# A hybrid decoder trunk on eight cores: every weight cast is made by POOL in place of ACT

## The chip, the cores and the metric

The kernel runs on the 8 cores of one Trainium2 chip. Each core runs the same program on its own share of the data: one prompt sequence of 2048 tokens and 16 of the 128 short sample sequences (8 tokens each). The cores don't talk to each other. The metric is the device time in microseconds (us) of the slowest core.

A core has five engines that run their own instruction streams and meet at semaphores: PE (TensorE, matmuls), DVE (VectorE), ACT (ScalarE), POOL (GpSimd) and SP (SyncE, which here only issues DMAs). PE's weight loads are listed apart, as PEld.

## The reference, cut to what matters

One layer of a gated hybrid block is computed for all tokens, and then a final RMSNorm:

```
mod = silu(c) @ w_ada + b_ada            # shift1, scale1, gate1, shift2, scale2, gate2
h = rmsnorm(x) * (1 + scale1) + shift1
z = h @ w_in                             # conf value, conf gate, rnn_x, rnn_gate, two merge gates
A: GLU -> causal depthwise conv (31 taps) -> LayerNorm -> swish -> @ w_conf_out
B: causal depthwise conv (4 taps) -> block gates r, i -> h_t = a_t*h_{t-1} + sqrt(1-a_t^2)*i_t*x_t
   -> * gelu(rnn_gate) -> @ w_rnn_out
x += gate1 * ((sigmoid(mA)*A + sigmoid(mB)*B) @ w_out)
h = rmsnorm(x) * (1 + scale2) + shift2
u = h @ w_up -> causal depthwise conv (3 taps) ; x += gate2 * ((gelu(g)*v) @ w_down)
```

All inputs and weights are float32 in memory. The matmuls take bfloat16, so each weight block has to be converted on the chip after it is loaded.

## The kernel before, in words

Activations lie with channels on the 128 partitions and tokens along the free dimension. The program makes two passes over the tokens; a pass takes 1024 prompt tokens as two tiles of 512, and the first pass has the 128 sample tokens as a third tile besides.

A weight matrix is cut into slabs: 128 output channels by all (or some) input channels, stored so that one slab is one DMA of 128 partitions. A slab has 1024 float32 values per partition for `w_ada`, `w_in`, `w_co`, `w_out` and `w_up`, 640 for `w_ro`, 512 for `w_dn` and 384 for the two recurrent gates `w_rg` and `w_ig`. 448 slabs are used in one execution. Each goes through `wload` (line 377): SP loads it into one of 3 staging buffers `WS`, and a cast writes it as bfloat16 into one of 4 buffers `WB`, from which PE takes its weights. `wget` is called when the program comes to the slab's matmuls; it writes out the loads and casts up to two slabs beyond the one asked for (`PF = 3`).

The program is one list of operations written in Python order. An engine runs its own operations of that list in that order, and before each it waits for the semaphores of what it depends on; an engine that waits holds up everything behind it in its own stream. A cast waits for its load and for PE to have finished with the slab that was four before in `WB`. A load waits for the cast of the slab three before in `WS`. `P.fence()` makes everything behind it wait for the last operation of each engine ahead of it.

The stages of a pass, in order, with the names that the profile shows:

- Front, first pass only: load X (9 DMAs on SP), RMS statistics (ACT `SQ` L511, PE L512), then eight rounds of `adaln` (two `w_ada` slabs a round: PE L468, ACT L470 writes `MOD`, DVE L475) and `norm_chunk` (DVE L524, L492, and L489, L490 for the sample tile), which writes `H`. The sample state `CS` (`CS32` in the code, 1.9 MB) is loaded by a DMA on POOL's queue; POOL then fills `UC` and `CSO` from it (L556, L558, L559).
- Conf branch: `w_in` slabs (PE L414), ACT sigmoid L568, DVE product L569; a 31-tap conv by diagonal matrices that DVE builds (`DG`, L585) and PE applies (L591), with the other 32 `adaln` slabs in between in the first pass; LayerNorm and `w_co`.
- Recurrent branch: `b1` (`w_in` slabs, evacuated by ACT L656 into `RX`), `b2` (4-tap conv on DVE, L671, L674, L677), `b3_p1` (gate slabs, PE L701; ACT tanh L704 and exponentials L707, L709), `b3_sqrt` (ACT L716), `b3_p2` (DVE only: L723, L724, the scan L736, L750). The ten channel blocks go through it in five pairs; the buffers `BT` are two sets, so the tanh of a block waits until DVE's L750 of the block two before. Then `w_ro` and the last `w_in` slabs.
- `w_out` with the residual (DVE L504; L500 and L502 for the sample tile), norm, and the channel-mixing part: `w_up` slabs (ACT L818), 3-tap conv by diagonals (DVE L842 builds, PE L852 applies), `w_dn` slabs (`ffn_down`).
- Final norm (DVE L890) and the output by DMAs on POOL's queue.

POOL's own work before the change is small: clearing and copying the conv halos (L573, L575, L578, L646 to L666, L810 to L828), the `CS` copies, and its DMAs.

Of the kernel before, what the change touches and what calls it, by code (L numbers as in the profile page):

```python
# [8 lines left out]
AF = mybir.ActivationFunctionType  # L9
# [264 lines left out]
def pass_tiles(p):  # L274
    tiles = [CT(0, 0, 512, "p"), CT(1, 512, 512, "p")]
    if p == 0:
        tiles.append(CT(2, TP, NS * TS, "s"))
    return tiles


def build_program(nc, P, wplan, dram):
# [3 lines left out]
    def alloc(name, shape, dt):  # L285
        nb = int(np.prod(shape[1:])) * (4 if dt == F32 else 2)
        nb = (nb + 63) // 64 * 64
        t = nc.alloc_sbuf_tensor_at(name, list(shape), dt, offset=off[0])
        off[0] += nb
        assert off[0] <= 229376, (name, off[0])  # L290
        A[name] = t.ap()
        return A[name]
# [26 lines left out]
    WS = alloc("WS", [128, NWS, 8 * 128], F32)  # L319
    WB = alloc("WB", [128, NWB, 8 * 128], BF16)  # L320
# [56 lines left out]
    def wload(m):  # L377
        key, kc, cast = wplan[m]
        src = dram[key[0]][key[1]] if len(key) == 2 else dram[key[0]][key[1], key[2]]
        ss = m % NWS  # L380
        P.dma("sp", WS[:, ss, 0:kc * 128], src, writes=[("ws", ss)])
        if cast:
            sb = m % NWB
            if (m % 2 == 0 and cast_mode[0] != "pool") or cast_mode[0] == "act":
                P.op("act", lambda e, ss=ss, sb=sb, kc=kc: e.activation(out=WB[:, sb, 0:kc * 128], in_=WS[:, ss, 0:kc * 128], func=AF.Copy),  # L385
                     reads=[("ws", ss)], writes=[("wb", sb)])
            else:
                P.op("pool", lambda e, ss=ss, sb=sb, kc=kc: e.tensor_copy(out=WB[:, sb, 0:kc * 128], in_=WS[:, ss, 0:kc * 128]),
                     reads=[("ws", ss)], writes=[("wb", sb)])

    def wget(key, kc, cast=True):
        if wplan is None:
# [114 lines left out]
    def rms_rstd(ct):  # L507
        b = psum()
        for ch in range(8):
            sq = SQ[:, ch % 2, 0:ct.cn]  # L510
            P.op("act", lambda e, ch=ch, sq=sq: e.activation(out=sq, in_=ct.flat2(X, ch), func=AF.Square), reads=[("X", ch, ct.idx)], writes=[("SQ", ch % 2)])  # L511
            P.op("pe", lambda e, ch=ch, sq=sq: e.matmul(PSB[b][:, 0:ct.cn], lhsT=ONES, rhs=sq, start=(ch == 0), stop=(ch == 7)),  # L512
                 reads=[("SQ", ch % 2), "ONES"], writes=[("ps", b)])
        rs, rk = nextstat()
        P.op("act", lambda e: e.activation(out=rs[:, 0:ct.cn], in_=PSB[b][:, 0:ct.cn], func=AF.Ln, bias=EPSB, scale=1.0 / D),
             reads=[("ps", b), "EPSB"], writes=[rk])
        P.op("act", lambda e: e.activation(out=rs[:, 0:ct.cn], in_=rs[:, 0:ct.cn], func=AF.Exp, scale=-0.5), reads=[rk], writes=[rk])
        return rs, rk


    def norm_chunk(ct, sec_scale, sec_shift, ch, rsk):
        rs, rk = rsk
        tb, tk = nexttb()
        P.op("dve", lambda e: e.tensor_tensor(out=ct.tmp(tb), in0=ct.flat(X, ch), in1=ct.tmp(rs), op=ALU.mult),  # L524
             reads=[("X", ch, ct.idx), rk], writes=[tk])
        affine(ct, ct.flat(H, ch), ct.tmp(tb), sec_scale, sec_shift, ch, [tk], [("H", ch, ct.idx)])
# [7 lines left out]
    hk = lambda k, ct: [("H", k, ct.idx)]  # L534

    pre_rstd = {ct.idx: rms_rstd(ct) for ct in pass_tiles(0)}
    cast_mode[0] = "act"
    for k in range(8):
        adaln(8 + k)
        adaln(k)  # L540
        for ct in pass_tiles(0):
            norm_chunk(ct, 1, 0, k, pre_rstd[ct.idx])
    cast_mode[0] = "act"

    for p in range(NPASS):
        tiles = pass_tiles(p)
# [16 lines left out]
        for ch in range(8):  # L563
            ov = proj(("w_in", ch), 8, hr, hk, tiles)
            og = proj(("w_in", 8 + ch), 8, hr, hk, tiles)
            for (ct, bv), (_, bg) in zip(ov, og):
# [3 lines left out]
                     reads=[("ps", bv), tk], writes=ct.k_w("UC", ch, 30))  # L570
# [5 lines left out]
            else:  # L576
                o, _ = STO["conf_p"]
                P.op("pool", lambda e, ch=ch, o=o: e.tensor_copy(out=ST[:, o + ch * 30:o + (ch + 1) * 30], in_=UC[:, ch, TP:TP + 30]),  # L578
                     reads=[("UC", ch, 2)], writes=[("ST", "conf_p", ch)])
# [3 lines left out]
        for ch in range(8):  # L583
# [3 lines left out]
                 reads=["IDB", "PV"], writes=[("DG", dsl)])  # L587
            for ct in tiles:
                b = psum()
                for j in range(KC):  # L590
                    P.op("pe", lambda e, ch=ch, j=j, dsl=dsl, ct=ct, b=b: e.matmul(PSB[b][:, 0:ct.cn], lhsT=DG[:, dsl, j, :], rhs=ct.halo_r(UC, ch, 30, j),  # L591
                                                                                  start=(j == 0), stop=(j == KC - 1)),
                         reads=[("DG", dsl)] + ct.k_r("UC", ch, 30), writes=[("ps", b)])
                P.op("act", lambda e, ch=ch, ct=ct, b=b: e.activation(out=ct.halo_r(UC, ch, 30, 0), in_=psv(ct, b), func=AF.Identity, bias=pv("bcd", ch), scale=1.0),  # L594
                     reads=[("ps", b), "PV"], writes=ct.k_s("UC", ch))
# [11 lines left out]
        for ti, ct in enumerate(tiles):  # L607
            bs, bq = psum(), psum()
            for ch in range(8):
# [13 lines left out]
                 reads=[("ps", bq), rk], writes=[rk])  # L623
# [4 lines left out]
            for ch in range(8):  # L628
# [5 lines left out]
                     reads=[tk, "PV"], writes=ct.k_s("UC", ch))  # L634
        ar = lambda k, ct: ct.halo_r(UC, k, 30, 0)
        ak = lambda k, ct: ct.k_s("UC", k)
        for f in range(8):
            oy = proj(("w_co", f), 8, ar, ak, tiles)
            for ct, by in oy:
                P.op("dve", lambda e, ct=ct, by=by, f=f: e.tensor_tensor(out=ct.flat(YA, f), in0=psv(ct, by), in1=ct.flat(YA, f), op=ALU.mult),  # L640
                     reads=[("ps", by), ("YA", f, ct.idx)], writes=[("YA", f, ct.idx)])
# [123 lines left out]
        def ensure_b2(upto):  # L765
            while b2n[0] <= min(9, upto):
                b2(b2n[0])
                b2n[0] += 1

        cast_mode[0] = "act"  # L770
        ensure_b1(6)
        ensure_b2(4)
        for m in range(5):
# [6 lines left out]
            b3_p2(j0)  # L780
            b3_p2(j1)
            ensure_b2(j1 + 5)
        cast_mode[0] = "act"
        gr = lambda k, ct: ct.flat2(HG, k)
        gk = lambda k, ct: [("HG", k, ct.idx)]
        for f in range(8):
            oy = proj_multi([(("w_ro", f, 0), 5, 0), (("w_ro", f, 1), 5, 5)], gr, gk, tiles)
            om = proj(("w_in", 44 + f), 8, hr, hk, tiles)
            for (ct, by), (_, bm) in zip(oy, om):
# [4 lines left out]
                     reads=[tk, ("YA", f, ct.idx)], writes=[("YA", f, ct.idx)])  # L794
# [91 lines left out]
        for ct in tiles:  # L886
            rs, rk = rms_rstd(ct)
            for ch in range(8):
                xk = ("X", ch, ct.idx)
                P.op("dve", lambda e, ct=ct, ch=ch, rs=rs: e.scalar_tensor_tensor(out=ct.flat2(X, ch), in0=ct.flat2(X, ch), scalar=pv("gf", ch), in1=ct.tmp2(rs), op0=ALU.mult, op1=ALU.mult),  # L890
                     reads=[xk, rk, "PV"], writes=[xk])
# [164 lines left out]
```

How the kernel before makes its waits and increments, by code:

```python
            def run(ename, eobj):  # L167
                waited = {}
                for o in per_eng[ename]:
                    ws = {}
                    for d in o.deps:
                        s, v = ticket(ops[d])
                        if ws.get(s, 0) < v:
                            ws[s] = v
                    if o.kind == "dma" and o.dval > 16:
                        if ws.get(o.dsem, 0) < o.dval - 16:
                            ws[o.dsem] = o.dval - 16
                    for s, v in ws.items():
                        if waited.get(s, 0) >= v:
                            continue
                        eobj.wait_ge(s, v)
                        waited[s] = v
                    ins = o.fn(eobj)
                    if o.kind == "dma":
                        ins.then_inc(o.dsem, 16)
                    elif o.sig:
                        ins.then_inc(sems[o.eng], 1)
                if ename in dsems:
                    last = {}
                    for o in per_eng[ename]:
                        if o.kind == "dma":
                            last[o.dsem] = o.dval
                    for s, v in last.items():
                        if waited.get(s, 0) < v:
                            eobj.wait_ge(s, v)
```

## Time and profile before

| | |
|---|---|
| Time before, median of 3 runs | 2106.96 us (2106.79 to 2107.61) |
| Profiled execution, span of its slowest core (core 1) | 2119.7 us |
| Spans of the cores 0 to 3 / 4 to 7, medians | 2117.8 / 2104.3 us |
| Granted TensorE clock, the same | 0.895 / 0.901 |
| Busy share: PE / DVE / ACT / POOL | 80% / 43% / 49% / 5% |
| Chain that ended last: PE / DVE / ACT / DMA | 71% / 14% / 6% / 4% |

The profiler's execution has no time of its own besides its spans: the slowest core's span is 12.7 us (0.6%) above the median run, and the spans of cores 4 to 7 are within 3 us of it. Rows are from core 1. A row of the timeline gives the start in us, the duration in us, engine, line, operation and tiles, how many instructions were merged, and in brackets the idle time of the engine ahead of it and what ended it.

### The profile page before, as it was taken

Reading aid. Unit: us, or ns where it says so; the run is one execution under the profiler, and the core shown is the slowest. Engines: PE = TensorE matmul, PEld = TensorE weight load, DVE = VectorE, ACT = ScalarE, POOL = GpSimd, SP = SyncE. Lnnn points to the kernel's source line nnn. Section 1 sums busy time; section 2 is a strip of 40 time slices with the busy share of each in tenths; the row PEclk is TensorE's granted clock in tenths of the full one; section 3 lists DMA queues with packets and bytes.
Section 4 is the critical chain, followed back from the end, with each engine's and each line's share of the span. In section 5 each row is a group of like instructions: output and inputs, shape, how many; then the busy total and the mean of one; then the engine's idle time right before and its main releaser. Section 6 shows DMA issues by size and latency. Waiting matters only on the chain.

```text
span 2119.5 us, 28040 instructions; the slowest of 8 cores (2104.0 to 2119.7 us)
## 1 busy us (share of the span) xinstructions
PE 1703.6 (80%) x8804; PEld 784.7 (37%) x8804; DVE 901.0 (43%) x1426; ACT 1032.1 (49%) x1578; POOL 96.3 (5%) x437
## 2 busy tenths in 40 slices
PE   2589795996369789999993789969844979999993
PEld 0245442443124344445441234424311423444441
DVE  0532113458843534443353433234496342433444
ACT  4533347468643444445543421273775445555542
POOL 2020000000000000000001000000000000000000
PEclk9999997998579789999995799979986988999996
DMA  6734332442124323333235320034312542334433
GB/s 211 213 120 138 119 91 59 120 118 58 41 80 125 92 70 114 106 100 107 84 99 155 113 89 1 4 87 129 107 54 63 140 119 76 119 120 119 118 92 119
DMA packets 71280, 216.77 MB, mean 102 GB/s; under 512 B 7856, under 2 KB 14016, under 8 KB 70752
## 3 DMA queue, kind: packets, MB, share of 16 engines
q1 hardware_dynamic: 67856, 199.26, 32.4%
q0 software_dynamic: 3280, 15.72, 2.1%
q8 instruction: 75, 1.23, 0.2%
q14 instruction: 69, 0.57, 0.1%
HBM read 202.76 MB, written 12.19 MB: 101 GB/s over the span
## 4 chain that ended last, share of the span: by engine, by line
PE 71%; DVE 14%; ACT 6%; issue 4%; DMA 4%; DVEq 0%; SPq 0%; POOL 0%; ACTq 0%; POOLq 0%
PE psb L414 47%; PE psb L591 11%; PE psb L852 6%; PE psb L430 3%; DVE BT L736 2%; DVE GT L524 2%; DVE GT L674 1%; DMA yT<-X 1%; DMA X<-xT 1%; DVE H L492 1%; DVE BT L723 1%; DMA WS<-w_ada 1%; DVE BT L724 1%; PE psb L512 1%; ACT SQ L511 1%
## 5 line engine op out<-in xcount | busy, mean ns | idle before, releaser
L414 PE MATMUL psb<-H,WB 128*128 128x512 bf16 (+1 forms) x4000 | 785.0, 356 | 46.0 <-DVE H L492 18.0
L414 PEld LDWEIGHTS psb<-H,WB 128*128 128x128 bf16 x4000 | 365.8, 99 | 455.9 <-issue 105.6
L385 ACT ACTIVATE WB<-WS 128x1024 bf16<-128x1024 f32 (+3 forms) x448 | 391.4, 890 | 179.0 <-PE psb L414 125.1
L591 PE MATMUL psb<-UC,DG 128*128 128x512 bf16 (+1 forms) x1240 | 242.2, 355 | 23.9 <-DVE DG L585 23.9
L504 DVE SCALAR_TENSOR_TENSOR X<-psb,MOD,X 128x512 f32<-128x512 f32 x224 | 166.1, 750 | 126.9 <-PE psb L414 110.7
L818 ACT ACTIVATE UPB<-psb 128x512 bf16<-128x512 f32 (+1 forms) x240 | 123.4, 533 | 190.4 <-PE psb L414 190.4
L857 DVE SCALAR_TENSOR_TENSOR GV<-psb,PV,FT 128x512 bf16<-128x512 f32 (+1 forms) x120 | 78.1, 669 | 311.8 <-PE psb L852 272.1
L414 PE MATMUL psb<-GV,WB 128*128 128x512 bf16 (+1 forms) x960 | 184.7, 355 | 0.0
L591 PEld LDWEIGHTS psb<-UC,DG 128*128 128x128 bf16 x1240 | 113.2, 98 | 144.2 <-issue 34.0
L852 PE MATMUL psb<-UPB,DG 128*128 128x512 bf16 (+1 forms) x720 | 141.6, 348 | 19.8 <-DVE DG L842 19.8
L512 PE MATMUL psb<-SQ,ONES 128*128 128x512 bf16 (+1 forms) x120 | 55.4, 490 | 100.3 <-ACT SQ L511 99.2
L701 PE MATMUL psb<-RX,WB 128*128 128x512 bf16 (+1 forms) x260 | 69.5, 421 | 73.7 <-ACT WB L385 29.0
L594 ACT ACTIVATE UC<-psb,PV 128x512 bf16<-128x512 f32 (+1 forms) x40 | 25.0, 624 | 209.8 <-PE psb L468 105.4
L414 PEld LDWEIGHTS psb<-GV,WB 128*128 128x128 bf16 x960 | 87.8, 100 | 94.7 <-issue 17.4
L430 PE MATMUL psb<-HG,WB 128*128 128x512 bf16 (+1 forms) x400 | 86.0, 375 | 45.7 <-DVE HG L750 33.4
L855 ACT ACTIVATE FT<-psb,PV 128x512 f32<-128x512 f32 (+1 forms) x120 | 74.5, 623 | 94.9 <-PE psb L852 90.4
L585 DVE TENSOR_TENSOR DG<-IDB,PV 128x3968 bf16<-128x3968 bf16 x16 | 68.5, 4296 | 95.5 <-PE psb L591 57.1
L852 PEld LDWEIGHTS psb<-UPB,DG 128*128 128x128 bf16 x720 | 64.8, 97 | 91.6 <-issue 26.0
L511 ACT ACTIVATE SQ<-X 128x512 bf16<-128x512 f32 (+1 forms) x120 | 62.2, 557 | 71.8 <-DMA X<-xT 36.2
L430 PEld LDWEIGHTS psb<-HG,WB 128*128 128x128 bf16 x400 | 38.1, 103 | 91.2 <-issue 60.3
L674 DVE SCALAR_TENSOR_TENSOR GT<-RX,PV,GT 128x512 f32<-128x512 bf16 (+1 forms) x100 | 67.1, 671 | 10.6
L414 PE MATMUL psb<-UC,WB 128*128 128x512 bf16 (+1 forms) x320 | 65.4, 362 | 7.3 <-ACT UC L633 7.2
(117 smaller groups left out, 1293.7 us busy)
## 6 DMA issues: line engine op xcount, KB each, us to landing
WS<-w_in SPq DMA_DIRECT2D x104, 512.0 KB, 4.2
WS<-w_up SPq DMA_DIRECT2D x96, 512.0 KB, 4.4
WS<-w_ada SPq DMA_DIRECT2D x48, 512.0 KB, 4.6
WS<-w_dn SPq DMA_DIRECT2D x96, 256.0 KB, 2.8
WS<-w_ro SPq DMA_DIRECT2D x32, 320.0 KB, 4.9
X<-xT SPq DMA_DIRECT2D x17, 512.0 KB, 12.9
yT<-X POOLq DMA_DIRECT2D x17, 512.0 KB, 7.4
WS<-w_co SPq DMA_DIRECT2D x16, 512.0 KB, 4.4
```

Source lines behind the costliest of these rows:

```text
L385: P.op("act", lambda e, ss=ss, sb=sb, kc=kc: e.activation(out=WB[:, sb, 0:kc * 128], in_=WS[:, ss, 0:kc * 128], func=AF.Copy), reads=[("ws ...
L414: P.op("pe", lambda e, b=b, k=k, ct=ct, w=w: e.matmul(PSB[b][:, 0:ct.cn], lhsT=w[:, k, :], rhs=rhs_fn(k, ct), start=(k == 0), stop=(k == k ...
L430: e.matmul(PSB[b][:, 0:ct.cn], lhsT=w[:, k, :], rhs=rhs_fn(koff + k, ct), start=first, stop=lastk),
L504: P.op("dve", lambda e: e.scalar_tensor_tensor(out=xv, in0=psv(ct, b), scalar=modp(ct, sec_gate, ch), in1=xv, op0=ALU.mult, op1=ALU.add), ...
L511: P.op("act", lambda e, ch=ch, sq=sq: e.activation(out=sq, in_=ct.flat2(X, ch), func=AF.Square), reads=[("X", ch, ct.idx)], writes=[("SQ", ...
L512: P.op("pe", lambda e, ch=ch, sq=sq: e.matmul(PSB[b][:, 0:ct.cn], lhsT=ONES, rhs=sq, start=(ch == 0), stop=(ch == 7)), reads=[("SQ", ch % ...
L591: P.op("pe", lambda e, ch=ch, j=j, dsl=dsl, ct=ct, b=b: e.matmul(PSB[b][:, 0:ct.cn], lhsT=DG[:, dsl, j, :], rhs=ct.halo_r(UC, ch, 30, j), ...
L674: P.op("dve", lambda e, ct=ct, tap=tap, tb=tb: e.scalar_tensor_tensor(out=ct.tmp(tb), in0=ct.halo_r(RX, j, 3, tap), scalar=pv("wrc", j * 4 ...
L818: P.op("act", lambda e, ct=ct, b=b: e.activation(out=ct.halo_w(UPB, sl, 2), in_=psv(ct, b), func=AF.Copy), reads=[("ps", b)], writes=ct.k_ ...
L852: P.op("pe", lambda e, ct=ct, sl=sl, o3=o3, b=b, tap=tap: e.matmul(PSB[b][:, 0:ct.cn], lhsT=DG3[:, dk, o3 + tap, :], rhs=ct.halo_r(UPB, sl ...
L855: P.op("act", lambda e, ct=ct, fa=fa, bg=bg: e.activation(out=ct.tmp(fa), in_=psv(ct, bg), func=AF.Gelu_apprx_tanh, bias=pv("bfd", cg), sc ...
L857: P.op("dve", lambda e, ct=ct, fa=fa, bv=bv: e.scalar_tensor_tensor(out=ct.flat(GV, gb + i), in0=psv(ct, bv), scalar=pv("bfd", cv), in1=ct ...
```

## The change

The cast in `wload` is now always an instruction of POOL (`tensor_copy`), at the same place in the list of operations, with the same buffers, the same loads and the same waits. The switch that chose between the engines (always "act" before) is gone. The line numbers behind it are smaller by 6 to 11: the cast is L382 after the change and L385 before.

```diff
-            if (m % 2 == 0 and cast_mode[0] != "pool") or cast_mode[0] == "act":
-                P.op("act", lambda e, ss=ss, sb=sb, kc=kc: e.activation(out=WB[:, sb, 0:kc * 128], in_=WS[:, ss, 0:kc * 128], func=AF.Copy),
-                     reads=[("ws", ss)], writes=[("wb", sb)])
-            else:
-                P.op("pool", lambda e, ss=ss, sb=sb, kc=kc: e.tensor_copy(out=WB[:, sb, 0:kc * 128], in_=WS[:, ss, 0:kc * 128]),
-                     reads=[("ws", ss)], writes=[("wb", sb)])
+            P.op("pool", lambda e, ss=ss, sb=sb, kc=kc: e.tensor_copy(out=WB[:, sb, 0:kc * 128], in_=WS[:, ss, 0:kc * 128]),
+                 reads=[("ws", ss)], writes=[("wb", sb)])
```

The first place is POOL's stream at the front of the program, where the sample state `CS` is loaded and copied; `UC` and `CSO` are what it is copied into. Before:

```order
L451 MEMSET HCAR 128x10
L452 MEMSET EPSB 128x1
L107 DMA CS_74<-cs_in 128x3840
L556 MEMSET UC 128x30
L558 CAST UC<-CS_74 128x16x30
L559 COPY CSO<-CS_74 128x16x22
```

And after the change, the same place:

```order
L445 MEMSET HCAR 128x10
L446 MEMSET EPSB 128x1
L382 CAST WB<-WS 128x1024 x18
L107 DMA CS_74<-cs_in 128x3840
L548 MEMSET UC 128x30
L550 CAST UC<-CS_74 128x16x30
L551 COPY CSO<-CS_74 128x16x22
```

Eighteen casts (the 16 `w_ada` slabs of the front and the first two of `w_in`) now stand ahead of the load of `CS`. The three rows behind the load come eight times, and only then the next two casts. So the load of `CS` is issued later than before, and the casts of the third and fourth `w_in` slab come behind its copies.

The second place is the start of the recurrent branch's gates in the first pass. ACT's stream before, from the first block of the first pair to the casts of the second pair's first gate:

```order
L385 ACTIVATE WB<-WS 128x384 x2
L704 ACTIVATE BT_78<-psb,HB 128x512 x2
...
L707 ACTIVATE BT_80<-BT_78,CNEG 128x1152
L709 ACTIVATE BT_81<-BT_78,CNEG 128x1152
L385 ACTIVATE WB<-WS 128x1024 x2
L704 ACTIVATE BT_82<-psb,HB 128x512 x2
...
L716 ACTIVATE BT_85<-BT_85 128x1152
L385 ACTIVATE WB<-WS 128x1024
L656 ACTIVATE RX<-psb 128x512 x2
```

POOL's stream after the change, from the same place to the last gate (L653 and L655 are the halo copies, L661 and L663 before, which wait for ACT's evacuation of `b1`):

```order
L382 CAST WB<-WS 128x384 x3
L382 CAST WB<-WS 128x1024 x3
L653 CAST ST<-RX 128x48
...
L382 CAST WB<-WS 128x1024
L382 CAST WB<-WS 128x384
...
L382 CAST WB<-WS 128x384 x3
L382 CAST WB<-WS 128x1024 x2
L382 CAST WB<-WS 128x384
...
L382 CAST WB<-WS 128x384 x11
```

The casts have left ACT's stream, where they stood between the exponentials and the next tanh, and stand in POOL's, with only the halo copies between them. Behind the first halo copies shown there are 3 casts of 1024 and 16 of 384 values per partition up to the last gate.

## Rows read from the trace of the kernel before

**Rows 1.** Cores: us from first to last instruction, mean granted TensorE clock.
```profile
core 1: 2119.7 us, clock 0.895
```

**Rows 2.** Windows: length; PE, PEld, DVE, ACT, POOL busy; clock, DMA share, GB/s.
```profile
464.00:606.00 142.00, 71.77 (x321) 30.44 (x318) 104.42 (x166) 104.80 (x151) 2.13 (x6) 0.71 0.22 64
...
752.00:1101.00 349.00, 338.20 (x2041) 172.80 (x2040) 138.33 (x279) 175.29 (x302) 26.93 (x190) 0.98 0.34 98
```

**Rows 3.** Waits: who waited for whom, us in total, times, longest us.
```profile
PE psb L701 <- ACT WB L385: 29.1, 10, 11.4
PE psb L468 <- ACT WB L385: 28.8, 16, 3.4
```

**Rows 4.** Costliest groups: ACT's casts, all forms together; busy us, mean ns.
```profile
L385 ACT ACTIVATE WB<-WS 128x1024 bf16<-128x1024 f32 (+3 forms) x448 | 391.4, 890 | 179.0 <-PE psb L414 125.1
```

**Rows 5.** Groups by form: POOL's casts from float32 to bfloat16, busy us and mean ns.
```profile
L558 POOL CAST UC<-CS 128x480 bf16<-128x480 f32 x8 | 4.7, 585 | 20.0 <-DMA CS<-cs_in 20.0
...
L813 POOL CAST UPB<-ST 128x32 bf16<-128x32 f32 x48 | 10.2, 213 | 0.4
```

**Rows 6.** One line's instructions: ns min/median/max of a POOL copy.
```profile
L573 POOL CAST CSO<-UC x8: 293/294/4217, 93.9 to 148.2; 128x128 f32<-128x128 bf16 x8
```

**Rows 7.** Timeline of the second pass, one scan and one halo copy.
```profile
1528.81 2.35 DVE L736 TENSOR_TENSOR_SCAN BT<-BT,HCAR,BT 128x1024 f32<-128x1024 f32 x1
1529.04 2.10 POOL L666 CAST ST<-RX 128x3 f32<-128x3 bf16 x1 [21.79 <-ACT RX L656]
```

**Rows 8.** DMA issues: engine, count, KB each, median us from issue to landing.
```profile
CS<-cs_in POOLq DMA_DIRECT2D x1, 1920.0 KB, 20.5
```

**Rows 9.** Two stretches of 5 us at the front, columns as in Rows 2.
```profile
25.00:30.00 5.00, 1.17 (x2) 0.21 (x2) 0.00 (x0) 1.90 (x3) 4.23 (x13) 1.00 0.99 313
...
35.00:40.00 5.00, 3.58 (x7) 0.62 (x6) 0.00 (x0) 3.56 (x7) 0.00 (x0) 1.00 0.01 4
```

**Rows 10.** Timeline of the front: first casts, two rounds of the norm, first projection.
```profile
45.18 2.94 ACT L385 ACTIVATE WB<-WS 128x1024 bf16<-128x1024 f32 x3
...
48.38 0.24 DVE L475 TENSOR_SCALAR MOD<-MOD,PV 128x17 f32<-128x17 f32 x1 [34.70 <-ACT MOD L470]
...
64.36 0.23 DVE L475 TENSOR_SCALAR MOD<-MOD,PV 128x17 f32<-128x17 f32 x1 [0.53 <-ACT MOD L470]
...
68.81 0.24 DVE L475 TENSOR_SCALAR MOD<-MOD,PV 128x17 f32<-128x17 f32 x1 [0.53 <-ACT MOD L470]
...
83.92 16.29 PE L414 MATMUL psb<-H,WB 128*128 128x512 bf16 x90 [0.76 <-DVE H L492]
...
93.91 0.29 POOL L573 CAST CSO<-UC 128x128 f32<-128x128 bf16 x1 [60.07 <-DVE UC L569]
```

**Rows 11.** Timeline of the gates in the first pass, first pair to DVE's first block.
```profile
464.38 0.94 ACT L385 ACTIVATE WB<-WS 128x384 bf16<-128x384 f32 x2
465.21 2.95 ACT L704 ACTIVATE BT<-psb,HB 128x512 f32<-128x512 f32 x6
...
471.97 1.99 ACT L385 ACTIVATE WB<-WS 128x1024 bf16<-128x1024 f32 x2
...
481.84 1.36 DVE L723 SCALAR_TENSOR_TENSOR BT<-BT,BT 128x1152 f32<-128x1152 f32 x1 [26.42 <-ACT BT L716]
```

**Rows 12.** The stretches from DVE's first to its fourth pair, both passes; columns as in Rows 2.
```profile
481.80:569.10 87.30, 45.56 (x213) 19.47 (x212) 78.05 (x127) 66.25 (x99) 2.13 (x6) 0.73 0.18 50
...
1526.10:1597.60 71.50, 36.95 (x141) 13.66 (x139) 64.30 (x77) 60.04 (x81) 2.58 (x3) 0.80 0.21 61
```

**Rows 13.** Timeline: the last pair in the first pass, DVE's fourth in the second.
```profile
583.87 1.38 ACT L385 ACTIVATE WB<-WS 128x640 bf16<-128x640 f32 x2
...
593.29 1.36 DVE L723 SCALAR_TENSOR_TENSOR BT<-BT,BT 128x1152 f32<-128x1152 f32 x1 [8.14 <-ACT BT L716]
...
1597.52 1.23 DVE L723 SCALAR_TENSOR_TENSOR BT<-BT,BT 128x1024 f32<-128x1024 f32 x1 [1.35 <-ACT BT L716]
```

**Rows 14.** Waits of PE for DVE's diagonals in the first pass's channel mixing.
```profile
PE psb L852 <- DVE DG L842: 10.8, 6, 2.0
```

More of the change, by code:

```diff
@@ L370, in st @@
         return ST[:, o:o + w]
-    cast_mode = ["act"]
     wreq = []
@@ L536, in build_program @@
     pre_rstd = {ct.idx: rms_rstd(ct) for ct in pass_tiles(0)}
-    cast_mode[0] = "act"
     for k in range(8):
@@ L542, in build_program @@
             norm_chunk(ct, 1, 0, k, pre_rstd[ct.idx])
-    cast_mode[0] = "act"
     for p in range(NPASS):
@@ L768, in ensure_b2 @@
                 b2n[0] += 1
-        cast_mode[0] = "act"
         ensure_b1(6)
@@ L782, in build_program @@
             ensure_b2(j1 + 5)
-        cast_mode[0] = "act"
         gr = lambda k, ct: ct.flat2(HG, k)
```

## The prediction, made before the changed kernel ran

> **What bounds the kernel now.** I started with the spans of the cores [rows 1] and then cut core 1's span into stages. The reader should see two kinds of stage in [rows 2]. In channel mixing PE is busy 338.2 of 349 us: there PE is the bound, and ACT, busy 175 us, can lose or gain casts without effect. In the gates of the recurrent branch PE is busy 72 of 142 us, and DVE and ACT 104 and 105 us each, so these two set the pace. The waits then tell what PE misses where it idles: casts on ACT are named for 29.1 us at the gates and 28.8 us at the `adaln` rounds [rows 3]. ACT's casts take 391.4 us in all [rows 4], but only in those two places do they stand where something is waited for. Last I read the timeline of both places.
>
> **What a cast costs on POOL.** The trace of before has no cast of a weight slab on POOL, but it has casts of the same types: 585 ns for 480 values per partition and 213 ns for 32 [rows 5]. That is 372/448 = 0.83 ns a value; extended, 1024 values take 585 + 544 x 0.83 = 1.04 us and 384 values 0.51 us. ACT's mean over all sizes is 0.89 us [rows 4], so POOL is about as fast. 448 casts make some 390 us on an engine that is 5% busy. Where PE works through a slab in 2 to 4 us, casts are hidden behind it, and I cost them at nothing there. Their cover is the buffer of four slabs; if POOL fell more than two slabs behind, PE would wait.
>
> **What POOL and DVE do to each other.** One copy on POOL takes 293 ns at best and once 4217 ns [rows 6]. In the second pass a halo copy of 3 values starts 0.23 us into a scan of DVE and ends when the scan ends, after 2.10 us [rows 7]. So a POOL instruction that reads the on-chip memory stands still while such a DVE instruction runs. Whether a DVE instruction stands still behind a POOL cast can't be read here, because POOL's copies are short. Its price lies between nothing and the whole cast, 1.04 or 0.51 us, less the gap that DVE leaves anyway: (87.30 - 78.05) / 126 = 0.07 us [rows 12]. I take the upper end, since the hold is seen in the other direction and these are the same two engines. The Trainium skill (SBUF — State Buffer, Who interferes with whom) says that whichever starts first holds a shared pair of ports for its whole instruction, when DVE has two inputs there or runs a two-port mode. The trace agrees for POOL as the loser; no row shows DVE as the loser. By that rule the sum is the one below; by what rows alone prove, it would be that of the second case.
>
> **The front.** Two things move. First, the load of `CS` (1920 KB, landing after 20.5 us [rows 8]) no longer runs beside X. At 313 GB/s [rows 9] its 1.97 MB are 6.3 us, and the statistics, which wait for X, end that much earlier. Second, ACT makes three casts, 2.94 us, after the statistics, and until then the loads stand still, 4 GB/s from 35 to 40 us [rows 9, 10]. On POOL these casts run as slabs land. So the norm loop of DVE, which begins at 48.4 us, would begin at 48.4 - 6.3 - 2.9 = 39.2 us. Its round is 68.81 - 64.36 = 4.45 us [rows 10], of which I take 0.3 us off for the cast that leaves ACT's stream there (it is bounded by nothing and the cast's 1 us), so eight rounds take 33 us and PE would start at 72 us in place of 83.9. Against that: 14 casts fall into this loop, and I take that four of five meet DVE in an instruction. Held by 14 x 0.8 x 1.04, DVE loses 12 us, and PE starts at 84 us as before. Then PE needs the third `w_in` slab 10 us after it starts (93.9 - 83.9 [rows 10]), but its cast stands behind `CS` now: cast 18 at about 68 us, the load 12 us beside three slabs (3.5 MB at 0.3 MB a us), eight groups of copies of 1.0 us each, and the cast: 90 us or so. So the third slab starts at about 92 us in either case, and the front comes out at -2 us. With DVE unheld PE could start earlier, but `CS` allows no more than -5; with everything late, +6.
>
> **The gates.** Entry: ACT makes casts of 0.94 and 1.99 us between PE's first results and DVE's first block at 481.84 us [rows 11]. DVE has idled 26.4 us then, so POOL's casts hold nobody. DVE starts 0.6 (the part behind PE's first result) + 2.0 = 2.6 us earlier. From there to the fourth pair DVE is the bound: it is busy 78.05 of 87.30 us in the first pass and 64.30 of 71.50 in the second [rows 12], and the rest are the gaps between its instructions. By the order of POOL's stream, 16 casts of 384 and 3 of 1024 values come in this time, released by PE's progress and not by DVE's. Each waits for DVE's running instruction, takes its turn, and holds the next: 16 x (0.51 - 0.07) + 3 x (1.04 - 0.07) = 7.0 + 2.9 = +9.9 us. Behind that hold in DVE's stream stand `b3_p2` and `b2`, and ACT's tanh waits for L750. In the last pair ACT is late and DVE idles 8.14 us; 1.38 us of casts are on that path [rows 13] and go away. One pass: 9.9 - 2.6 - 1.4 = +5.9 us; in the second DVE had 1.35 us of idle ahead of its fourth pair [rows 13] that takes up as much: +4.5. Both passes: +10 us. Unheld, the gates give -2 x (2.6 + 1.4) = -8 us.
>
> **The rest.** In the norm of the second pass DVE feeds PE, and two casts (third and fourth `w_in` slab) land in it: at most 2 x 1.04 = +2 us. In `w_dn` of the first pass each cast is released when PE ends a slab, just when DVE comes to the residual of the sample tile, which has two such inputs; DVE then comes later to the diagonals for which PE already waits 10.8 us in 6 places [rows 14]. With 0.3 to 0.4 us each, +2 us. Fences, the conv stage and the first half of the conf branch: nothing, because PE has two or more slabs cast ahead there.
>
> **The sum.** -2 + 10 + 2 + 2 = +12 us. These are differences within one profiled execution, whose span of 2119.7 us [rows 1] is 12.7 us above the median run; I add them to the median of the runs, since the cores 4 to 7 of that execution end near it: 2107 + 12 = **2119 us**.
>
> **Rivals.** (1) *POOL's casts hold DVE (the forecast), 2119 us*, alone between 2110 and 2129, as the 30 or so holds at the gates count by half or the front goes to its bad end. (2) *POOL alone waits, and DVE is never held: faster.* Front -5, gates -8, the rest nothing: -13, so 2094 us. For it: no row shows a longer DVE instruction; the scan that a halo copy ran into kept its 2.35 us [rows 7]. Against it: those copies are too short to be felt. It decides from the point where a cast delays DVE by less than about a quarter of its length: then the gates gain, as 4.0 us a pass outweigh 9.9 x 1/4, and the front's -3 to -5 come on top. (3) *Part of the hold cancels the gain: no change.* At a quarter to half of the hold (40%: 9.9 x 0.4 - 4.0 = 0 a pass) the gates are near nothing, the rest +2 and the front -3: 2106 us, within the 0.2% (4.2 us) that a measurement of this kernel can tell from no change. (4) *POOL starves:* DVE's instructions follow each other with gaps of 0.07 us, and a cast might miss several turns. If each of the 19 casts a pass came one scan (2.35 us [rows 7]) late and PE, `b1` and `b2` waited for half of that, a pass would lose 22 us more: 2160 us. Against it: the halo copy got its turn right at the scan's end.
>
> **How the numbers follow.** Chances: (1) 0.60, (2) 0.22, (3) 0.13, (4) 0.05. The forecast is that of (1). The range is 2092 to 2131 us: it takes in (2) with 2 us to spare, (3), and the forecast's own spread with 2 us above it, and leaves out (4) and what lies beyond the bad end of the front together with a full hold. Faster by over 0.2%: (2), 0.22, and a few hundredths of (3): 0.24. Slower by over 0.2%: (1) without its lowest part and (4): 0.63. Same: 0.13.
>
> **What would show it.** Right: in the gates DVE's instructions with two inputs become longer or have gaps of 0.4 to 1 us that end with a cast of POOL; the scan's mean rises above 2.35 us or its period grows; casts on POOL take 1.04 us where DVE is idle and up to 3 us where it is not; DVE's first block comes about 2.6 us sooner after the stage's start. At the front the first projection starts between 72 and 84 us and PE then waits for a cast behind the `CS` copies, or just doesn't. Wrong: DVE's times and gaps in the gates as before (then case 2); PE waiting for POOL's casts in channel mixing; or a cast that takes far longer than 1.04 us beside an idle DVE, which would raise every term.

## The result, and the profile after

The changed kernel took 2112.04 us (median of nine executions) against 2107.28 us for the kernel before, run beside it: a ratio of 1.0023, 95% interval 1.0013 to 1.0032, or 4.8 us more. The prediction had the sign and the range, but named 12 us. Executions in which four cores or more ended late at a lower granted clock are left out of all times here, some in which only two did (0.89 in place of 0.90, some 25 us late) are kept and widen the intervals of runs 3, 5, 6, 11 and 12, and the trace of run 7 is of the first kind and is not read.

Spans of the cores of the changed kernel, in us, and their clock; the profiled execution of before had [rows 1]:

```profile
core 4: 2111.3 us, clock 0.898
core 5: 2104.6 us, clock 0.900
```

The two kernels give DVE the same 1426 instructions in the same order, so the n-th one can be compared. The table below gives, worked out from the traces, when some of them start: the median over cores 4 to 7 of before (whose other die ended later, [rows 1]), and how much earlier (-) or later (+) they start in the changed kernel and in runs 4, 2 and 3 told further down (medians over eight cores). Each column is one execution; stretches in which two kernels do not differ still differ by up to 1.5 us. The first and last "product" of channel mixing is DVE's product for the diagonals.

```
DVE instruction                     before  changed  ahead   gates   feed-
                                      (us)   kernel  only    only    forward only
norm loop of the front, first         48.8    -8.7    -9.0    -0.4    -0.8
conf branch, first product            92.6    -3.3    -3.3    -1.0    -0.2
conf branch, last product            148.1    -2.5    -2.4    -1.0    -0.2
conf output, first product           379.1    -5.4    -4.5    -0.8    +0.4
gates, first block                   482.1    -8.7    -7.9    -0.9    +0.4
gates, fourth pair                   569.3    -4.8    -8.2    +3.7    +0.4
gates, last pair                     593.5    -2.9    -8.2    +5.6    +0.4
channel mixing, first product        750.6    -3.3    -8.8    +5.6    +0.4
channel mixing, last product        1095.3    +0.4    -8.9    +5.3    +1.5
second pass: conf output, first     1422.1    +0.3   -10.6    +5.1    +1.1
gates, first block                  1518.0    -2.4   -13.7    +5.3    +1.0
gates, fourth pair                  1589.3    +1.2   -13.9    +8.6    +2.1
channel mixing, first product       1744.0    +3.0   -12.4   +10.3    +3.5
last instruction but the output     2085.8    +4.1   -11.1   +11.5    +4.8
```

In the changed kernel (second column) the lead is 8.7 us when DVE starts on the gates, 2.9 us at their last pair, and nothing after the first pass of channel mixing. It is won ahead of the gates and lost in the gates and in channel mixing.

**The casts on POOL.** Costliest groups by form on core 4: count, then busy us and mean ns; they answer to [rows 4, 5].

```profile
L382 POOL CAST WB<-WS 128x1024 bf16<-128x1024 f32 x280 | 315.9, 1135 | 607.4 <-PE psb L408 322.6 <-PE psb L424 69.3 <-PE psb L462 57.9
L382 POOL CAST WB<-WS 128x512 bf16<-128x512 f32 x96 | 57.6, 610 | 58.2 <-PE psb L408 54.9 <-DMA WS<-w_dn 2.4
L382 POOL CAST WB<-WS 128x384 bf16<-128x384 f32 x40 | 35.9, 910 | 69.8 <-PE psb L693 61.0 <-PE psb L408 5.9 <-DMA WS<-w_rg 1.9
```

The 512 form at 610 ns is what [rows 5] extended to; the 1024 form was forecast at 1.04 us and takes 1.135 us on average, waits included. The 384 form takes 910 ns on average where 0.50 us is its time alone: these are the gate slabs, which wait for DVE. What PE now waits for, in place of [rows 3] (us in total, times, longest):

```profile
PE psb L462 <- POOL WB L382: 19.7, 12, 3.0
PE psb L693 <- POOL WB L382: 6.9, 2, 5.0
```

**The gates.** Windows of core 4 from DVE's first to its fourth pair, both passes; columns as in [rows 2], to be held against [rows 12]:

```profile
472.00:563.00 91.00, 43.54 (x191) 17.98 (x190) 82.07 (x126) 57.04 (x81) 20.29 (x25) 0.68 0.19 55
1519.40:1594.80 75.40, 35.11 (x125) 12.76 (x124) 68.17 (x77) 51.11 (x63) 22.91 (x23) 0.74 0.23 67
```

DVE's busy time (third group) grew from 78.05 to 82.07 us and from 64.30 to 68.17 us, the stretches from 87.3 to 91.0 and from 71.5 to 75.4. So the loss is all in DVE's instructions, which became longer: 4 us a pass, where 9.9 us were forecast. Three places of core 5's timeline (start, length in us) show how:

```profile
478.00 1.58 POOL L382 CAST WB<-WS 128x1024 bf16<-128x1024 f32 x2
478.15 1.01 DVE L725 TENSOR_TENSOR FX<-BT,ST 128x16 f32<-128x16 f32 x1
...
488.25 0.17 DVE L725 TENSOR_TENSOR FX<-BT,ST 128x16 f32<-128x16 f32 x1
...
488.72 3.48 POOL L382 CAST WB<-WS 128x1024 bf16<-128x1024 f32 x2 [0.54 <-PE psb L693]
488.84 3.05 DVE L728 TENSOR_TENSOR_SCAN BT<-BT,HCAR,BT 128x1024 f32<-128x1024 f32 x1
...
521.87 2.35 DVE L728 TENSOR_TENSOR_SCAN BT<-BT,HCAR,BT 128x1024 f32<-128x1024 f32 x1
522.03 2.49 POOL L382 CAST WB<-WS 128x384 bf16<-128x384 f32 x1 [0.82 <-PE psb L693]
524.33 0.15 DVE L730 COPY HCAR<-BT 128x1 f32<-128x1 f32 x1
```

An instruction of 0.17 us that starts behind a 1024 cast takes 1.01 us; the scan of 2.35 us takes 3.05 us when the cast began first. But when the scan began first (third place), the cast waits, ends 0.30 us after it, and the scan and the copy behind it keep their times. Each holds the other until it has ended. How much DVE loses follows from that. On the eight cores 96 DVE instructions of the first pass's stretch became over 0.1 us longer, and every one of them ended behind a cast: it lost what was left of the cast at its own start, less 0.14 to 0.21 us, which pass beside the cast.

Summed over the 19 casts of this stretch on core 5, against the same instructions before: three casts of 1024 values add 0.65 to 0.83 us each, 2.2 us in all (forecast 2.9); sixteen of 384 add 2.2 us (forecast 7.0). Nine of the sixteen begin with 0.15 us or more of a DVE instruction still to run; they wait behind it, end 0.30 to 0.36 us after it and cost the next one 0 to 0.11 us. The other seven begin between two instructions, in the last 0.12 us of one or within 0.04 us of its start, and cost 0.16 to 0.33 us.

**The front.** Core 5: the norm loop, the first projection on PE, the copies of `CS`, the third `w_in` cast and PE's wait for it; they answer to [rows 10].

```profile
40.53 0.44 DVE L469 TENSOR_SCALAR MOD<-MOD,PV 128x17 f32<-128x17 f32 x1 [25.98 <-ACT MOD L464]
47.10 0.23 DVE L469 TENSOR_SCALAR MOD<-MOD,PV 128x17 f32<-128x17 f32 x1 [0.53 <-ACT MOD L464]
53.44 0.23 DVE L469 TENSOR_SCALAR MOD<-MOD,PV 128x17 f32<-128x17 f32 x1 [0.53 <-ACT MOD L464]
...
80.87 0.78 POOL L550 CAST UC<-CS 128x480 bf16<-128x480 f32 x1 [11.07 <-DMA CS<-cs_in]
...
81.36 7.81 PE L408 MATMUL psb<-H,WB 128*128 128x512 bf16 x41 [3.75 <-DVE H L486]
...
89.26 1.49 DVE L561 TENSOR_TENSOR UC<-psb,GT 128x512 bf16<-128x512 f32 x3 [4.72 <-PE psb L408]
89.89 2.02 POOL L382 CAST WB<-WS 128x1024 bf16<-128x1024 f32 x2
...
91.06 7.30 PE L408 MATMUL psb<-H,WB 128*128 128x512 bf16 x39 [1.90 <-POOL WB L382]
```

The loop begins at 40 us in place of 48.4, but its round is 6.3 us in place of 4.45 [rows 10], so PE starts at 81 us and not at 76. PE is released there by DVE's `H` and works without a pause up to the first product at 89.26 us, which needs the first two `w_in` slabs alone. So DVE sets the end of the loop, and the third slab behind the `CS` copies costs PE 1.90 us after it.

### The profile page after: what moved, and what is told of

The parts are those of the page before. It is cut to its first block, busy times and chain, and to the rows that moved or that the text cites. A ratio compares the mean times of both kernels' runs of the same rounds, so it can differ in the third digit from the quotient of the medians.

```text
span 2111.3 us, 28717 instructions; the slowest of 8 cores (2102.3 to 2111.3 us)
## 1 busy us (share of the span) xinstructions
PE 1694.3 (80%) x8804; PEld 781.8 (37%) x8804; DVE 946.5 (45%) x1426; ACT 670.9 (32%) x1130; POOL 526.9 (25%) x885
## 4 chain that ended last, share of the span: by engine, by line
PE 71%; DVE 15%; ACT 5%; issue 4%; DMA 3%; POOL 1%; DVEq 0%; SPq 0%; ACTq 0%; POOLq 0%
PE psb L408 47%; PE psb L583 11%; PE psb L841 7%; PE psb L424 4%; DVE BT L728 2%; DVE GT L518 2%; DVE GT L666 1%; DVE H L486 1%; DMA yT<-X 1%; DMA X<-xT 1%; DVE BT L715 1%; DVE BT L716 1%; ACT SQ L505 1%; PE psb L506 1%; DVE HG L742 1%
## 5 line engine op out<-in xcount | busy, mean ns | idle before, releaser
L382 POOL CAST WB<-WS 128x1024 bf16<-128x1024 f32 (+3 forms) x448 | 437.6, 985 | 827.8 <-PE psb L408 416.7
L408 PE MATMUL psb<-GV,WB 128*128 128x512 bf16 (+1 forms) x960 | 178.4, 347 | 0.0
L841 PE MATMUL psb<-UPB,DG 128*128 128x512 bf16 (+1 forms) x720 | 147.1, 358 | 22.0 <-DVE DG L831 22.0
L666 DVE SCALAR_TENSOR_TENSOR GT<-RX,PV,GT 128x512 f32<-128x512 bf16 (+1 forms) x100 | 75.3, 753 | 10.6
L693 PEld LDWEIGHTS psb<-RX,WB 128*128 128x128 bf16 x260 | 26.9, 112 | 132.9 <-issue 119.1
L812 POOL CAST ST<-UPB 128x32 f32<-128x32 bf16 x48 | 10.1, 210 | 253.2 <-ACT UPB L807 253.2
```

The source lines that it names most:

```text
L408: P.op("pe", lambda e, b=b, k=k, ct=ct, w=w: e.matmul(PSB[b][:, 0:ct.cn], lhsT=w[:, k, :], rhs=rhs_fn(k, ct), start=(k == 0), stop=(k == k ...
L666: P.op("dve", lambda e, ct=ct, tap=tap, tb=tb: e.scalar_tensor_tensor(out=ct.tmp(tb), in0=ct.halo_r(RX, j, 3, tap), scalar=pv("wrc", j * 4 ...
L693: P.op("pe", lambda e, b=b, t=t, k=k, ct=ct, w=w: e.matmul(PSB[b][:, 0:ct.cn], lhsT=w[:, t, :], rhs=xr(k, ct), start=(t == 0), stop=(t == ...
L841: P.op("pe", lambda e, ct=ct, sl=sl, o3=o3, b=b, tap=tap: e.matmul(PSB[b][:, 0:ct.cn], lhsT=DG3[:, dk, o3 + tap, :], rhs=ct.halo_r(UPB, sl ...
```

## The experiments

All are cut from the two kernels by one function that says which engine casts slab `m`. Slabs are numbered in the order of use: the first pass has 0 to 247, the second 248 to 447; from the layer norm on the second pass's number is the first pass's with 200 added. The norm loop of the front uses 0 to 15, the gates' bound stretch casts 101 to 119, its last pair 120 to 123, channel mixing 152 to 247.

```diff
+    def on_act(m):
+        return ...
...
+            if on_act(m):
+                P.op("act", ... e.activation(out=WB[...], in_=WS[...], func=AF.Copy), ...)
+            else:
+                P.op("pool", ... e.tensor_copy(out=WB[...], in_=WS[...]), ...)
```

**1. Gates back to ACT.** `return m % 200 in range(101, 124)`

> All casts on POOL except the 23 slabs a pass whose casts fall between DVE's first block at the gates and the last pair (gate slabs of the second to fifth pair, the last input slabs, the first output slabs), which ACT casts. Theory A (a cast on POOL holds DVE only for the time of its data, about 0.3 us for 384 values and 0.85 us for 1024, and hardly at all when it began behind a running DVE instruction; the gates lost about 6 us in the first pass and 4 us in the second that way): these come back, ACT's casts in the last pair cost about 1 us a pass, so about 8 us below the changed kernel, 2104 us. Theory B (the loss lies in the feed-forward stage and in the norm, and the gates are about even): within 2 us of the changed kernel, 2111 us.

2101.8 us, ratio to the kernel before 0.9970 (0.9958 to 0.9983): 2 us below A's forecast, and B falls. Window of core 5 over the stretch of [rows 12]:

```profile
474.10:561.10 87.00, 43.09 (x191) 17.82 (x190) 78.03 (x126) 65.11 (x98) 3.36 (x6) 0.71 0.16 48
```

DVE is back at 78.03 us in 87.0.

**2. Only the gates on POOL.** `return m % 200 not in range(101, 124)`

> The kernel before with only those 23 slabs a pass cast on POOL. Theory A: DVE's instructions from its first block to the end of the last pair become about 4 us a pass longer, the last pair about 1 us; ACT's relief in the last pair gives nothing, since DVE is late there: +8 to +10 us, 2116 us. Theory B: +2 us, 2109 us. A hold of each cast's whole length (0.50 us and 1.04 us) would give +18 us, 2125 us.

2118.7 us, ratio 1.0049 (1.0036 to 1.0063), some 10 us above the kernel before: A's forecast was 3 us too low, B falls, and so does a loss of each cast's whole length. The same window on core 5:

```profile
481.00:572.90 91.90, 46.66 (x216) 20.01 (x214) 82.71 (x126) 57.97 (x82) 21.28 (x25) 0.74 0.19 57
```

The table's column "gates only" has it by place: 4.6 us to the fourth pair and 1.9 us to the last in the first pass, 3.3 and 0.7 us in the second.

**3. Only channel mixing on POOL.** `return not (152 <= m < 248 or m >= 352)`

> The kernel before with only the feed-forward slabs (w_up, w_dn, both passes) cast on POOL. Theory A: PE is the bound there and only the residual of the sample tile is held: +2 to +4 us, 2110 us, all of it in the first pass. Theory B: +5 us or more, 2112 us. If the stage's difference between the two profiles is only scatter between cores: 0, 2107 us.

2112.1 us, ratio 1.0036 (1.0006 to 1.0066). Slower; by the medians 4.3 us, between A and B. Over the cores the first pass of the stage took 345.0 to 348.1 us, against 344.7 to 344.8 on cores 4 to 7 of before; the second took 303.0 to 306.0 us, against 303.0 to 303.5, so not all of the loss lies in the first pass, as A had it.

**4. Only what lies ahead of the gates' bound stretch on POOL.** `return not (m <= 100 or 248 <= m <= 300)`

> The kernel before with POOL casting everything ahead of the gates' DVE-bound stretch (first 101 slabs; in the second pass the first 53), ACT the rest. Theory A: the changed kernel's lead at DVE's first block of the gates stands, 8.7 us in the first pass, and 1.5 us is added in the second: about 2097 us, clearly faster than the kernel before. Theory B (that lead is scatter, or DVE's holds in the norm loop of the front eat it): 2104 us or more.

2096.2 us, ratio 0.9942 (0.9928 to 0.9955): A. Runs 2 to 4 ran beside a median of 2107.8 us and add up to 10.9 + 4.3 - 11.6 = +3.6 us; the changed kernel measured +4.8. The 56 slabs between the gates and channel mixing were not tried alone.

**5. Each cast of the bound stretch twice.** The second one writes a buffer (`SQ`) that is idle there.

```diff
+            if m % 200 in range(101, 120):
+                P.op("pool", ... e.tensor_copy(out=SQ[...], in_=WS[...]), reads=[("ws", ss), ("SQ", 0)], ...)
```

> The changed kernel with each of the 19 casts a pass that fall into DVE's bound stretch at the gates followed by a second cast of the same slab into an idle buffer that nobody reads. Theory A (who begins first): the second cast finds DVE at work, waits for its end and costs the next instruction less than 0.11 us: 19 x 0.08 = 1.5 us a pass, +3 us over the changed kernel, 2115 us. Theory C (each cast delays DVE by its data, whoever begins): 19 casts of 0.32 or 0.85 us, 7.7 us a pass, +15 us, 2127 us. Theory D (each costs the mean seen so far, 0.23 us): +9 us, 2121 us.

Three executions took 2114.6 to 2118.2 us and two 2143.6 and 2145.6 us (ratio 1.011, 0.9997 to 1.0223). The three lie nearer to A's 2115 us than to D's 2121, but the times scatter too much to decide; the trace tells more. Window, and the first of these pairs of casts in the timeline of core 5:

```profile
474.30:569.70 95.40, 44.94 (x190) 18.64 (x189) 86.51 (x126) 57.03 (x81) 38.62 (x44) 0.65 0.18 53
```
```profile
477.19 1.13 POOL L385 CAST WB<-WS 128x1024 bf16<-128x1024 f32 x1
477.35 1.00 DVE L731 TENSOR_TENSOR FX<-BT,ST 128x16 f32<-128x16 f32 x1
478.27 1.03 POOL L388 CAST SQ<-WS 128x1024 bf16<-128x1024 f32 x1
478.46 0.89 DVE L732 TENSOR_TENSOR BT<-BT,FX 128x16 f32<-128x16 f32 x1
```

DVE is busy 86.51 us: the second 19 casts added some 4 us, as much as the first. That is theory D's mean of 0.2 us in this stretch, and A's reason for 0.08 us falls: the second cast does not find DVE at work, it begins at 478.27 us while DVE comes out of its hold, is first again, and the next instruction of 0.19 us takes 0.89. These lines also show how long a hold lasts: the casts end at 478.32 and 479.30 us, the held instructions 0.03 and 0.05 us after them, which is their own 0.17 and 0.19 us less 0.14. C falls too: it had some 7.7 us a pass for the second casts.

**6. Only `w_dn` on POOL.** `return not ((152 <= m < 248 or m >= 352) and wplan[m][0][0] == "w_dn")`

> The kernel before with only the 96 w_dn slabs (512 values each) cast on POOL. Theory A (residual of the sample tile held, then the diagonals late for PE, which waits in 5 gaps of 9.4 us together in the first pass): the gaps grow to 11 us, +2 us, and no change in the second pass, which has no sample tile: 2109 to 2110 us. Theory B (w_up's casts take part in it, by loads or otherwise): w_dn alone 0 to +1 us, 2107 us.

2107.1 us, ratio 1.0011 (0.9964 to 1.0057). Theory A falls: nothing on six of eight cores, 2 us on the other two. PE's wait for the diagonals on core 4 in this run, and in run 3 behind it:

```profile
PE psb L849 <- DVE DG L839: 10.9, 6, 2.0
```
```profile
PE psb L848 <- DVE DG L838: 12.6, 6, 2.6
```

**7. Only `w_up` on POOL.** As run 6 with `"w_up"`.

> The kernel before with only the w_up slabs (1024 values each) cast on POOL. In the profiles with POOL in the feed-forward stage the additions of the sample tile's residual grew by 1.4 to 3.2 us in the first pass, nearly all beside casts of 1024 values, and w_dn alone did nothing. Theory A2 (the last residuals of a w_dn group meet the casts of the next w_up slabs): as with all feed-forward slabs, waits of PE for the diagonals 10 to 12 us in place of 9.4, and +3 to +5 us, 2111 us. Theory B2 (it takes both kinds of slab, since w_dn's casts push w_up's later): 2107 to 2108 us.

2109.7 us, ratio 1.0010 (1.0000 to 1.0019). One to two us, between the two theories and at the edge of the noise: `w_up` may carry part of the loss by itself. By the medians both kinds together (run 3) cost more than the sum of runs 6 and 7, but the intervals overlap, so that B2's part stays open.

**8. The last pair back to ACT, in the changed kernel.** `return m % 200 in range(120, 124)`

> The changed kernel with the four slabs cast in the last pair of the gates (three output slabs of 640 values, one of 1024) on ACT, as before. Theory A: the hold of 1.9 us in the first pass and 0.5 us in the second goes, ACT is late again, as in the kernel before: 2.4 us below the changed kernel, 2110 us. Rival (the forecast's step: ACT sets the pace of the last pair, so that its casts cost 1.4 us a pass): 1 to 3 us above the changed kernel, 2114 us.

2108.5 us, ratio to the kernel before 1.0001 (0.9992 to 1.0010) where the changed kernel has 1.0023. A's side, with twice its 2.4 us; the forecast's own step falls. The four casts lengthen DVE's instructions between the fourth and the last pair by 1.8 to 1.9 us on each core of the changed kernel, and here by nothing; where the other half of the gain lies was not followed. DVE's wait for ACT ahead of the last pair is that of [rows 13] in this run (core 5) and, behind it, in the changed kernel (core 4, with the wait of ACT's tanh ahead of it):

```profile
589.07 1.36 DVE L722 SCALAR_TENSOR_TENSOR BT<-BT,BT 128x1152 f32<-128x1152 f32 x1 [8.13 <-ACT BT L715]
```
```profile
581.13 2.94 ACT L696 ACTIVATE BT<-psb,HB 128x512 f32<-128x512 f32 x6 [2.35 <-DVE HG L742]
...
589.11 1.36 DVE L715 SCALAR_TENSOR_TENSOR BT<-BT,BT 128x1152 f32<-128x1152 f32 x1 [8.13 <-ACT BT L708]
```

**9 and 10. The kernel before with the `CS` load behind X.** All casts on ACT; run twice.

```diff
-            P.dma("pool", CS32, dram["cs_in"], writes=["CS32"])
+            P.dma("pool", CS32, dram["cs_in"], reads=[("X", ch, q) for ch in range(8) for q in (0, 2)], writes=["CS32"])
```

> The kernel before, all casts on ACT, with one thing changed: the load of CS waits until X has landed. Theory A (6.3 us of the front is the bandwidth that CS takes from X): DVE's norm loop begins 6 us sooner, at 42.5 us, and PE's first projection and all that follows are 5 to 6 us sooner: 2102 us. Rival (CS then takes the bandwidth from the weights of the loop, and its copies come late): 2107 us or more.

> The same kernel as the run with all casts on ACT and the CS load behind X, timed again, since few of its runs were comparable: 4 to 6 us below the kernel before, 2102 to 2103 us; if the front's lead is lost before the end, 2107 us.

The first time: 2103.2 us, one execution. The second time: 2101.9 us, ratio 0.9973 (0.9961 to 0.9985). DVE's loop began at 42.5 us, 6.4 us sooner, and all that follows kept 6 us. The load itself, DMA issues with count, KB and median us to landing, against 20.5 us in [rows 8]:

```profile
CS<-cs_in POOLq DMA_DIRECT2D x1, 1920.0 KB, 10.9
```

**11 and 12. The mixture.** POOL casts slabs 0 to 3, 18 to 100 and 248 to 300, ACT the rest, and `CS` follows X as in run 9; run twice.

> As the run with POOL casting everything ahead of the gates' bound stretch, except that ACT casts the 14 slabs of DVE's norm loop at the front and the CS load follows X. Theory A (13 to 15 casts in this loop hold DVE for 9 us): the loop, 49.4 us there from its first instruction to the first product of the conf branch, goes back to 44 us, so PE's work begins 5 us sooner: 2092 us. Theory B (the loop's end is set by the third w_in slab behind the CS copies, whatever DVE does): 2096 us, as that run.

> The same kernel as the run with POOL casts ahead of the gates' bound stretch, ACT casts in the norm loop of the front and behind, and the CS load behind X, timed again for its interval: 2089 to 2091 us, 17 us below the kernel before.

Of eighteen executions nine took 2089.3 to 2090.3 us and nine 2113.8 to 2118.1 us; the ratios are 0.9984 (0.9936 to 1.0032) and 0.9952 (0.9902 to 1.0002). So the intervals do not show a gain; the first nine lie 18 us, 0.9%, below the kernel before. The loop of the front on core 5:

```profile
39.86 0.24 DVE L476 TENSOR_SCALAR MOD<-MOD,PV 128x17 f32<-128x17 f32 x1 [25.49 <-ACT MOD L471]
...
55.70 0.23 DVE L476 TENSOR_SCALAR MOD<-MOD,PV 128x17 f32<-128x17 f32 x1 [0.53 <-ACT MOD L471]
60.13 0.24 DVE L476 TENSOR_SCALAR MOD<-MOD,PV 128x17 f32<-128x17 f32 x1 [0.53 <-ACT MOD L471]
...
83.06 1.29 DVE L568 TENSOR_TENSOR UC<-psb,GT 128x512 bf16<-128x512 f32 x2 [4.43 <-PE psb L415]
```

It begins as early as with POOL and has rounds of 4.43 us, as before; the first product comes at 83 us in place of 89. With the holds gone and `CS` earlier the front keeps all of its 9 us, and B's 2096 us falls. The run changes both at once; that DVE's holds set the loop's end in the changed kernel is read from PE's waits there (The front, above).

## Why the prediction was right in kind and wrong in size

**The step that failed** is the term of the gates: "16 x (0.51 - 0.07) + 3 x (1.04 - 0.07) = 7.0 + 2.9 = +9.9 us". It measured 4.0 us in the first pass and 3.9 in the second. The mechanism was right: run 2 has the cost alone, run 1 takes it away, run 5 doubles it. Two parts of the size were wrong. I charged every hold with the whole cast less a gap of 0.07 us. DVE is indeed held until the cast ends, but the held instruction starts up to 0.3 us behind the cast's start and needs 0.14 to 0.21 us of its own beside it: 0.16 to 0.33 us of 0.50 are lost for 384 values, 0.65 to 0.83 of 1.04 for 1024. And nine of the sixteen began behind a DVE instruction; they were done 0.30 to 0.36 us after it, where I had let each take its whole 0.51 us from there, and cost next to nothing. The Trainium skill (SBUF — State Buffer, Who interferes with whom) has the first engine hold the ports for its whole instruction; the traces agree, as every DVE instruction that became over 0.1 us longer ended behind its cast.

The measured hold is 4.0/9.9 = 40% of the forecast one. That is the case that rival (3) prices at no change, and with the gates' hold alone put right the forecast's sum would be +1 us. That the kernel came out slower rests on losses in the last pairs and in channel mixing that the sum did not have, so the sign was right partly by luck.

**The last pair**: -1.4 us a pass was forecast, and the changed kernel lost 1.9 and 0.5 us there. Core 5 of the kernel before:

```profile
584.02 1.35 DVE L750 TENSOR_TENSOR HG<-BT,HG 128x1152 bf16<-128x1152 f32 x1
584.07 1.38 ACT L385 ACTIVATE WB<-WS 128x640 bf16<-128x640 f32 x2
...
585.52 2.94 ACT L704 ACTIVATE BT<-psb,HB 128x512 f32<-128x512 f32 x6
```

ACT's casts ended at 585.45 us and its tanh began behind them; but DVE's product, which frees the tanh's buffer, ended at 585.37. It had been the second releaser by 0.1 us, and the wait was put down to the later one only. With the casts gone ACT waits for DVE (the 2.35 us in run 8), and DVE is held by four more casts, which I had left out of the hold.

**Entry**: -2.6 us a pass forecast; in the table -8.7 + 5.4 = -3.3 and -2.4 - 0.3 = -2.7 us from the conf output to the gates' first block. The 1.99 us of casts between ACT's two blocks of tanh are gone, as said:

```profile
460.41 2.95 ACT L696 ACTIVATE BT<-psb,HB 128x512 f32<-128x512 f32 x6
...
467.17 2.92 ACT L696 ACTIVATE BT<-psb,HB 128x512 f32<-128x512 f32 x6
...
475.15 1.36 DVE L715 SCALAR_TENSOR_TENSOR BT<-BT,BT 128x1152 f32<-128x1152 f32 x1 [18.43 <-ACT BT L708]
```

From the first tanh to DVE's block are 14.7 us, against 16.6 in [rows 11]. That POOL holds nobody there was not so: 12 to 15 casts lengthened the convolutions of DVE by 8 to 9 us, and its idle ahead of the block fell from 26.4 to 18.4 us, which is what hid them.

**The front**: -2 us forecast, -2.5 measured, with its parts: start at 39.2 us forecast, 38.9 to 40.7 measured; 6.3 us for `CS` alone, 6.0 and 6.4 in runs 9 and 10; hold in the loop 12 us, measured 7.6 to 9.8 over 13 casts and the first `CS` copies; third slab at 92 us, PE began it at 91.06 on core 5. So PE's work began 3 us earlier than forecast, and the wait for the third slab gave 2 of them back. The 0.3 us a round for ACT's casts was not tried: run 12 has them in the loop, as before.

**Conv stage**: forecast at nothing, it gave -5.4 + 2.5 = -2.9 us from the conf branch's last product to the conf output (run 4: -2.1), which stays away where ACT casts there (runs 2 and 3). ACT's evacuations of the `adaln` rows no longer stand behind a cast there, and DVE's products behind them gain 0.9 to 1.7 us on what stands ahead of them; that this is the path of the gain was not followed further. I had argued the cover from PE alone and left ACT's own stream out.

**The rest**: the residual of the sample tile is held as forecast, but hardly beside `w_dn` alone (run 6: 0 to 0.9 us). It is met by 1024 casts of the next `w_up` slabs, at the end of each group. Core 4 of the changed kernel:

```profile
878.23 0.65 DVE L496 TENSOR_TENSOR X<-GT,X 128x128 f32<-128x128 f32 x1
...
880.32 1.04 POOL L382 CAST WB<-WS 128x1024 bf16<-128x1024 f32 x1 [1.37 <-PE psb L408]
880.50 1.00 DVE L496 TENSOR_TENSOR X<-GT,X 128x128 f32<-128x128 f32 x1
```

An addition of 0.29 us takes 1.00. Such holds add 1.5 to 3.2 us over the stage, and the stage grew by 0.8 to 6.5 us on the eight cores, 3.4 on average; +2 was forecast. The two casts in the norm of the second pass, +2 forecast, are not to be seen above the scatter.

So of the sum of +12 us the gates' hold was about 11 us too high over both passes (5.9 in the first; in the second 9.9 less the 1.35 us of idle, against 3.9), the norm's 2 us did not come and the conv stage's 2.9 us were missed as a gain; the last pairs' 5 us (3.3 and 1.9) and 2 to 3 us in channel mixing were missed as losses. That leaves 12 - 11 - 2 - 3 + 5 + 2 = +3 us; the other 2 us to the measured 4.8 are not placed.

## What to carry to other kernels

An engine for a side job is chosen place by place: POOL's casts cost DVE 0.2 us each on average (0 to 0.83) at the gates, where DVE is the bound with two operands in the on-chip memory, ACT's cost nothing there and 1 to 3 us where ACT's stream is waited for; the mixture of run 4 (0.9942) beat both pure versions. Before costing a removed wait, look at when the second releaser was done: here it was 0.1 us behind the first. And a hold is priced by what is left of the other engine's instruction when one's own begins, not by its whole length.

## What the runs showed of the hardware that was not expected

Not every DVE instruction was held. Three groups of core 4 by form, busy us and mean ns; before, their means were 292, 750 and 235 ns:

```profile
L496 DVE TENSOR_TENSOR X<-GT,X 128x128 f32<-128x128 f32 x56 | 21.5, 384 | 5.8
L498 DVE SCALAR_TENSOR_TENSOR X<-psb,MOD,X 128x512 f32<-128x512 f32 x224 | 164.3, 748 | 118.8 <-PE psb L408 104.7 <-DMA WS<-w_out 3.7
L469 DVE TENSOR_SCALAR MOD<-MOD,PV 128x17 f32<-128x17 f32 x16 | 8.2, 526 | 73.0 <-ACT MOD L464 73.0
```

The residuals of the prompt tiles, which take one operand from the matmul's accumulators, kept 750 ns: 126 of the 224 ran beside a cast, and none was longer than in the kernel before by 0.01 us; the additions with two operands in the on-chip memory did not, and neither did a one-input instruction on 17 values, which more than doubled. The Trainium skill (SBUF — State Buffer, Who interferes with whom) exempts an instruction with at most one such operand unless it runs in a two-port mode; the first two groups agree, and whether the third is that mode no run here shows.

A slightly longer wait of PE went with a loss larger than itself. The same 18 matmuls of channel mixing on core 4 and, behind it, on core 5:

```profile
884.03 5.92 PE L841 MATMUL psb<-UPB,DG 128*128 128x512 bf16 x18 [2.90 <-DVE DG L831]
```
```profile
886.53 3.12 PE L841 MATMUL psb<-UPB,DG 128*128 128x512 bf16 x18 [2.15 <-DVE DG L831]
```

And 12 us around them on the same cores, where the clock is the third number from the end:

```profile
879.00:891.00 12.00, 9.10 (x40) 4.00 (x38) 7.40 (x15) 1.74 (x3) 1.04 (x1) 0.72 0.33 113
```
```profile
879.00:891.00 12.00, 9.85 (x60) 4.96 (x59) 9.61 (x22) 1.75 (x3) 3.02 (x5) 1.00 0.59 189
```

On core 4 the granted clock fell while PE waited, to 0.50, the lower level of 1.2 GHz, and stayed there from 884 to 889 us; on core 5 it kept 1.00. Behind a wait that was 0.75 us longer the 18 matmuls took 2.8 us longer. Core 4's stage took 351.2 us and core 5's 345.5. The time of the kernel is that of the slowest core, so such a chance fall counts in full; no run here isolated it.
